# First gate/up weights issued behind the merge weights of columns 3 to 5; zero columns of the conv input written once per buffer

### What does this kernel compute?

```python
z = x @ w_in                       # q, k, v | pooling input | two gates
mix = (sigmoid(gate_a) * (attn(q, k, v) @ w_branch_attn)
       + sigmoid(gate_p) * (pool(u) @ w_branch_pool)) @ w_out
x1 = layer_norm(ALPHA * x + mix)
a = x1 @ w_ffn_gate                # 1024 -> 2816
u = x1 @ w_ffn_up
ap = jnp.pad(a, ((0, 0), (2, 0), (0, 0)))               # two zero positions in front
a = sum(ap[:, i:i + s] * conv_w[i] for i in range(3)) + conv_b   # causal depthwise conv
out = layer_norm(ALPHA * x1 + (gelu(a) * u) @ w_ffn_down)
```

### What does the change do?

The three `wgu` loads that were issued ahead of the merge of half 1 (behind `wout`) are issued one by one at the end of its columns 3, 4 and 5, each after that column's own `wm` load (column 5 has none). In half 0 the zero columns of `abuf` are written for the first two column groups only, once for each buffer; nothing else writes them in half 0.

```diff
@@ merge(half), end of column j
             mg_load()
+            if half == 1 and 3 <= j < 6:
+                p7_load()
@@ p7_gen(half, xT)
         for f in range(NF):
             ab = abuf[f % 2]
-            if half == 0:
+            if half == 0 and f < 2:
                 memset("dve", ab[:, 0:2], 0.0)
-            else:
+            if half == 1:
                 cp("dve", ab[:, 0:2], halo[:, f, :])
@@ ahead of the weave of M1 and O0
     M1 = Stream(merge(1))
     O0 = Stream(oproj(0, 1.35), 120.0)
-    for _ in range(3):
-        p7_load()
     weave([M1, O0], [M1, O0])
```

### Where does the old version spend its time?

The page is one execution under the profiler, slowest core; times in us unless marked ns, Lnnn a source line. Parts: engine busy times, 40 slices in busy tenths (PEclk is TensorE's granted clock), DMA queues, the critical chain, the costliest instruction groups (busy, mean ns, idle before and its releaser), DMA issues.

```text
span 984.3 us, 16898 instructions; the slowest of 8 cores (974.1 to 984.3 us)
## 1 busy us (share of the span) xinstructions
PE 934.5 (95%) x4992; PEld 473.7 (48%) x4992; DVE 581.6 (59%) x1066; ACT 454.6 (46%) x832; POOL 224.2 (23%) x227
## 2 busy tenths in 40 slices
PE   3878998999999999899999999999999999999996
PEld 1334555566666664344444444444444444444442
DVE  4368956464433332465468778762777666664756
ACT  0146676667777762145545465652003555554000
POOL 3354555421111122244412323220000000000000
PEclk9989999999999999999999999999999999999999
DMA  8963110323212149853367573599233544440221
GB/s 135 174 138 73 34 34 12 78 55 64 60 34 55 34 102 162 154 160 97 108 117 156 135 140 81 95 223 171 105 111 109 122 71 84 70 84 0 97 97 65
DMA packets 31386, 95.73 MB, mean 97 GB/s; under 512 B 4864, under 2 KB 8448, under 8 KB 30528
## 3 DMA queue, kind: packets, MB, share of 16 engines
q0 software_dynamic: 12384, 52.37, 31.8%
q1 hardware_dynamic: 18912, 42.28, 13.4%
HBM read 125.89 MB, written 16.78 MB: 145 GB/s over the span
## 4 chain that ended last, share of the span: by engine, by line
PE 81%; DMA 7%; DVE 5%; issue 4%; ACT 1%; POOL 1%; DVEq 0%; SPq 0%; ACTq 0%; POOLq 0%
PE ps L416 81%; DMA wm<-wm 3%; DMA ropeS<-ropeS 3%; DMA xT<-xT 1%; DVE t L436 1%; DVE cbuf L449 1%; DVE hT L436 1%; POOL P L436 1%; DVE row L449 1%; PE ps L420 1%; ACT cbuf L433 1%; ACT abuf L433 0%; DVE PT L818 0%; DVE kmbd L599 0%; DVE row L436 0%
## 5 line engine op out<-in xcount | busy, mean ns | idle before, releaser
L416 PE MATMUL ps<-x1T,wgu 128*128 128x512 bf16 x1408 | 310.9, 379 | 4.3 <-DVE hT L436 2.2
L416 PEld LDWEIGHTS ps<-x1T,wgu 128*128 128x128 bf16 x1408 | 137.2, 98 | 171.3 <-issue 8.3
L449 DVE SCALAR_TENSOR_TENSOR cbuf<-abuf,small,cbuf 128x512 f32<-128x512 f32 x176 | 145.1, 825 | 100.3 <-ACT cbuf L433 89.8
L433 ACT ACTIVATE PT<-ps 128x512 bf16<-128x512 f32 (+1 forms) x288 | 154.1, 572 | 86.4 <-PE ps L416 80.3
L416 PE MATMUL ps<-xT,wm 128*128 128x512 bf16 x512 | 127.1, 381 | 4.4 <-DMA wm<-wm 4.4
L416 PE MATMUL ps<-PT,Vp 128*128 128x256 bf16 (+1 forms) x584 | 106.2, 265 | 4.4 <-DVE PT L818 4.3
L416 PE MATMUL ps<-q,k 72*128 72x256 bf16 x576 | 107.7, 268 | 0.1
L433 ACT ACTIVATE abuf<-ps 128x512 f32<-128x512 f32 x88 | 52.3, 595 | 109.6 <-PE ps L416 109.6
L407 POOL DMA_DIRECT2D wgu<-wgu x44 | 23.9, 543 | 293.3 <-PE ps L416 285.6
L416 PE MATMUL ps<-xT,wqk 128*128 128x512 bf16 x256 | 65.6, 399 | 19.5 <-DMA xT<-xT 18.4
L436 POOL TENSOR_TENSOR mix<-m,m 128x512 bf16<-128x512 f32 x32 | 41.6, 1299 | 179.5 <-DVE m L449 175.1
(11 more groups left out here) (102 smaller groups left out, 1024.9 us busy)
## 6 DMA issues: line engine op xcount, KB each, us to landing
wgu<-wgu POOLq DMA_DIRECT2D x44, 512.0 KB, 6.2
wm<-wm POOLq DMA_DIRECT2D x16, 768.0 KB, 7.7
xres<-x SPq DMA_DIRECT2D x16, 512.0 KB, 5.3
x1s<-row SPq DMA_DIRECT2D x16, 512.0 KB, 2.9
row<-x1s SPq DMA_DIRECT2D x16, 512.0 KB, 8.5
out<-row SPq DMA_DIRECT2D x32, 256.0 KB, 2.0
xT<-xT POOLq DMA_DIRECT2D x3, 1024.0 KB, 11.1
wda<-wd POOLq DMA_DIRECT2D x5, 512.0 KB, 8.4
```

Source lines behind the costliest of these rows:

```text
L416: S.op("pe", lambda e: e.matmul(out, lhsT, rhs, start=start, stop=stop), reads=[lhsT, rhs], writes=[out])
L433: S.op("act", lambda e: e.activation(out=out, in_=in_, func=func, **kw), reads=rd, writes=[out])
L449: S.op(eng, lambda e: e.scalar_tensor_tensor(out=out, in0=in0, scalar=scalar, in1=in1, op0=op0, op1=op1), reads=rd, writes=[out])
```

### How long did it take before?

| what | value |
| --- | --- |
| time, median of 3 | 984.43 us |
| the profiled execution: its own time / span of its slowest core (core 4) | 985.91 us / 984.3 us |
| spans of cores 0 to 7 | 974.1, 979.9, 976.5, 977.9, 984.3, 975.9, 982.6, 975.3 us |
| wait of TensorE for `wm` in the merge of half 1, cores 0 to 7 | 1.9, 2.4, 3.1, 3.3, 4.4, 2.1, 3.5, 1.7 us |
| granted TensorE clock from 395 to 420 us, cores 0 to 7 | 1.00, 1.00, 0.93, 0.93, 0.93, 1.00, 0.93, 1.00 |
| core 4: TensorE / VectorE / ScalarE / GpSimd busy | 934.5 / 581.6 / 454.6 / 224.2 us |
| core 4: issues by GpSimd, in order: `wm` / `wout` / three `wgu` / `wm` | 364.04 / 364.62 / 365.15 to 366.75 / 375.93 us |
| core 4: mean DMA share, 365 to 375 / 375 to 385 / 385 to 395 / 395 to 405 us | 1.06 / 1.03 / 0.99 / 1.03 |
| core 4: mean DMA share, 420 to 440 / 440 to 460 / 460 to 480 us | 0.59 / 0.44 / 0.27 |
| core 4: next `wm` issues after 375.93 us | 386.38, 401.32, 426.52, 445.54 us |
| core 4: first product that reads `wgu` | 483.6 us |
| writing the two zero columns (line 453), 22 times | 60 ns each |

### Did it help?

The kernel now needs 0.51% less time.

The kernel after took 978.82 and 980.06 us, the kernel before 984.45 us (median of 4, 984.25 to 984.74): ratio 0.9949, 95% interval 0.9925 to 0.9973, a gain of 5.0 us by the means. All means of times leave out executions in which some core's mean granted clock lay under 0.98 (of the kernel after, two of 1019 and 1035 us), and as the ratios of two experiments (the loads moved alone, and all three loads right behind column 3's load) take in some of these, the means are what counts there.

A forecast was written before the change was run, and what follows sets the result against it. TensorE was taken to bound the stretch; removing core 4's 4.4 us wait and 1.8 us of clock gives 984.4 - 6.2 = 978.2 us, put at 978.6 as some may be lost again, 8 in 10 between 976.0 and 981.8 us.

The forecast's parts named there:

- That the wait would go: TensorE's 4.4 us wait for column 3's weights in the second merge goes, with 7 us to spare.
- How much earlier the load would land: Without 1536 KB ahead, column 3's merge load lands about 11.7 us earlier, near 391.3 us; TensorE needs it at 398.7 us.
- That the wait costs clock as well: The 88 products behind column 3's wait took 20.84 us; at the later pace 19.0 us, so 1.8 us more.
- That core 4 would give the whole time its 6.2 us: Core 4 gains 4.4 + 1.8 = 6.2 us and stays slowest at about 978.1 us; time falls to 978.2 us.
- an allowance for what might be lost again: Some of core 4's gain may be lost again, so 978.6 us was said instead of 978.2 us.
- That the moved loads would come in time and hurt nothing: Issued near 427, 446 and 463 us, they land ahead of use from 483.6 us even at 27.4 us each.
- The way to a slower kernel that was named: Each moved load delays the output projection 6.2 us in the first layer norm: 996.8 us; slower by over 0.2%: 0.04.
- That the writes left out lie beside the path: Memsets take 1.2 us off VectorE, beside TensorE; at best they give part of the 2.0 us TensorE waited behind them.

### Why was the prediction right, and which of its terms was off?

Predicted were 978.6 us, 8 in 10 between 976.0 and 981.8; measured were 979.4 us. The main cause of the gain: column 3's merge weights no longer stand behind three gate/up loads in the queue. Their load lands after 17.0 instead of 27.1 us on the slowest core, TensorE no longer waits 4.4 us for it, and it no longer runs the next products at the lower clock, which had cost 1.8 us. With the loads moved alone the kernel took 979.7 against 982.4 us beside it; with the zero columns alone, 982.4 against 982.4 us.

- **That the wait would go: right.** The prediction took the load to be late because of the bytes in front of it. When all three gate/up loads were issued right behind it instead, so that the same bytes kept the engines busy in the same stretch, the load took 14.3 to 17.0 us on the eight cores, no core waited and the time was 979.7 against 982.4 us. So it is the bytes ahead of it in the queue, and not the bytes in the stretch. A fourth gate/up load added in front made it 3.4 us later still and the kernel 5.8 us slower (ratio 1.0058, 1.0040 to 1.0076).
- **How much earlier the load would land: 11.7 us predicted, 10.1 us measured on core 4.** The price was the mean of a stretch, 131 KB/us, or 3.9 us for each of the three loads of 512 KB. The runs give 3.0 to 3.5 us. There was room: the load came 5.7 us ahead of its use, 7 had been predicted.
- **That the wait costs clock as well: right.** Counting the 88 products behind the wait against the pace of later ones gave 1.8 us. The short stretches show it: clock 0.50 from 405 to 407 us with 7 products in 2 us, against 1.00 with 11 in the kernel after. In the trace of the kernel before, four of the eight cores had a lowered clock in that stretch (0.94 from 395 to 425 us); in the four traces without the wait (the kernel after twice, the loads moved alone, and all three loads right behind column 3's) no core had. On core 4 the stretch gave 6.2 us, as summed.
- **That core 4 would give the whole time its 6.2 us: the term that was mis-sized.** The prediction took 6.2 us off the median of 984.4 us and came to 978.2 (978.6 with an allowance for what might be lost again); measured were 979.4 us in the mean, a gain of 5.0 us, and on two other occasions 3.7 us (the whole change) and 2.8 us (the loads alone). The first gain alone, 2.7 to 7.4 us by its interval, would not tell 5.0 from 6.2; the other two lie clearly below 6.2. Against the 2.8 us the forecast gain would have been more than twice too large, so that the number came so close on the first occasion is in part luck. The trace it argued from was of an execution of 985.91 us, 1.5 us above the median, with the longest wait on the core that arrived last: 985.91 - 6.2 = 979.7 us would have been nearer. When the kernel before was traced again, the longest wait, 4.8 us, was on a core that was not the slowest. What falls is the maximum over eight cores of arrival plus wait plus clock.
- **That the moved loads would come in time and hurt nothing: right.** They landed after 13.9, 11.9 and 6.2 us, the last 13.6 us ahead of the first product that reads any of these weights. The way to a slower kernel that was named, 6.2 us of delay from each of them in the first layer norm, did not come about: TensorE of core 4 has no wait from 355 us to that product.
- **That the writes left out lie beside the path: right.** They were 20 writes of 60 ns, 1.2 us; the busy time of VectorE on core 4 fell from 581.6 to 580.8 us. Of the 2.0 us that TensorE waited "for" them, 1.5 us is now put down to another small operation of VectorE, ahead of the same products. With these writes left out alone the time did not change (982.4 against 982.4 us), though a gain of up to 1.5 us is not excluded.

What stays open: why column 3's load takes 24 to 27.5 us on different cores with the same bytes in front, and why the kernel before took 982.4 us on one occasion and 984.5 and 984.7 us on two others, while the kernel after took 979.4 and 981.0 us. The size of the gain, 2.8 to 5.0 us, hangs on both. What else the cores do to each other at that moment was not tried.

### What carries over to other kernels?

A load with a near deadline should be issued ahead of loads whose use is far off, when they share a queue: here each 512 KB in front cost 3.0 to 3.5 us, and issuing the three loads right behind it was as good as issuing them 55 us and more later than before (979.7 us both times). Price a wait of TensorE with what follows it: count the products behind the wait against the same number later on. And before a core's gain is taken off the time, compare the profiled execution's own time with the median, and ask which core would be slowest next.

### What had not been expected

- The cost in front was nearly even: the load of 768 KB took 15.5 us with none, 25.3 us with three, 28.7 us with four loads of 512 KB ahead of it (means of the cores of three runs; another pair gives 16.4 and 25.6 us with none and with three).
- The length of the wait alone does not tell the loss of clock. One core of the kernel before waited 2.5 us and had 0.94 from 395 to 425 us; another, with the zero columns written twice and the loads as before, waited 3.3 us and kept 1.00.
- A longer wait cost more than itself: the mean wait grew by 3.4 us (from 2.53 to 5.98) with the fourth load, the time by 5.8 us, as all eight cores then lost clock, and most of them more of it (88 products in 21.54 us on its slowest core, where 20.84 us had been seen behind a wait of 4.4 us).
